# Spreading the latent norms' partition sums through the third inner tile of the value projection

## The diff under test

In weight block 0 and 1 of the value projection the products and their order are as before. The two `columns` calls behind block 0 are taken out. Inside block 1, at inner tile k = 2, each token tile's three matmuls are now followed by that tile's column of the query latent's squares and that of the key-value latent's; the last one signals VectorE. `columns` takes a list of tiles in place of a count.

```diff
-            def columns(bank, source, tiles=TT, at=0):
+            def columns(bank, source, tiles=range(TT), at=0):
 
-                for tt in range(tiles):
+                for tt in tiles:
...
                         mm = product(ps[0:n, tt, :], [t[:, k, a:a + n] for t in x1],
                                      [front(b, lo, 2, 512)[:, kk, :] for lo in (0, 1)], k == 0, k == 7)
+                        if k == 2:
+                            if tt == 0:
+                                pe.wait_ge(s_cqacc, 2)
+                                pe.wait_ge(s_kvacc, 1)
+                            columns(5, sq2, range(tt, tt + 1))
+                            col = columns(5, sqacc, range(tt, tt + 1), at=5)
+                            if tt == TT - 1:
+                                col.then_inc(s_ccol, 1)
                 mm.then_inc(f_used[b % 3], 1)
-                if c == 0:
-                    pe.wait_ge(s_cqacc, 2)
-                    pe.wait_ge(s_kvacc, 1)
-                    columns(5, sq2)
-                    columns(5, sqacc, at=5).then_inc(s_ccol, 1)
-                elif c == 1:
+                if c == 1:
...
-                    columns(4, msq[:, 0, :], 2).then_inc(n_col, 1)
+                    columns(4, msq[:, 0, :], range(2)).then_inc(n_col, 1)
```

## The computation

```python
z = rms_norm(x, g_mix) @ w_in
q_f, k_f, v_f, f_logit, c_q, c_kv, k_r = jnp.split(z, offs, axis=-1)
fox_v = v_f                                            # the value projection
logf = jax.nn.log_sigmoid(f_logit + b_f)               # the gate; summed over time later
q_m = rms_norm(c_q, g_cq) @ w_uq                       # latent norm over 384
ckv = rms_norm(c_kv, g_ckv)                            # latent norm over 256
```

## Baseline

| what | value |
|---|---|
| median of 3 runs | 834.97 us |
| profiled execution, its own time / its span | 833.26 us / 831.5 us |
| TensorE busy | 805.9 us, 97% of the span |
| VectorE / ScalarE / GpSimd busy | 66% / 48% / 39% |
| share of the chain that ended last | TensorE 88% |
| GpSimd L2159, the split of a weight block (128x1024), at 70.10 us | 2.44 us |
| VectorE L1625, gate sums (8x832), at 70.31 us | 3.10 us |
| VectorE L1629, gate sums (8x832), at 74.07 us | 1.01 us |

### Its profile

How to read it: one execution, slowest core, us unless ns; L and a number is a source line. 1 busy time by engine, 2 the same in 40 slices (tenths; PEclk the granted TensorE clock), 3 DMA queues, 4 the chain that set the end, 5 groups by cost and what they waited for, 6 DMA issues and landing times.

```text
span 831.5 us, 15894 instructions
## 1 busy us (share of the span) xinstructions
PE 805.9 (97%) x5841; PEld 764.0 (92%) x5841; DVE 546.4 (66%) x996; ACT 401.9 (48%) x740; POOL 321.0 (39%) x191
## 2 busy tenths in 40 slices
PE   6999999999999999999999999999999999999995
PEld 6987998788887999988899999999999999999995
DVE  5244466777779746457588998888989886312214
ACT  6433565666677334454365555555445555222210
POOL 2652853273311125630382333332333345443420
PEclk9999999999999999999999999999999999999998
DMA  7333432100025333330032133332222232323103
GB/s 251 108 111 96 165 98 67 60 21 26 27 76 176 117 102 115 107 108 27 21 133 84 70 102 101 101 100 71 82 100 101 101 114 70 114 71 95 45 2 114
DMA packets 26535, 75.91 MB, mean 91 GB/s; under 512 B 3040, under 2 KB 7336, under 8 KB 26344
## 3 DMA queue, kind: packets, MB, share of 16 engines
q1 hardware_dynamic: 26480, 75.16, 28.5%
HBM read 68.62 MB, written 6.53 MB: 90 GB/s over the span
## 4 chain that ended last, share of the span: by engine, by line
PE 88%; DVE 5%; issue 2%; ACT 2%; DMA 1%; POOL 1%; SPq 0%; DVEq 0%; ACTq 0%
PE ps L471 27%; PE ps L473 26%; PE ps L472 26%; PE ps L619 2%; PE ps L637 2%; PE ps L881 1%; PE ps L489 1%; DVE sqacc L1861 1%; DMA wraw<-w_front 1%; PE ps L602 1%; PE ps L497 1%; DVE hlo L1939 1%; PE ps L601 1%; POOL wlo L2159 1%; ACT whi L1062 0%
## 5 line engine op out<-in xcount | busy, mean ns | idle before, releaser
L471 PE MATMUL ps<-hhi,whi 128*128 128x288 f32 x896 | 268.2, 299 | 10.3 <-DVE hlo L1543 6.9
L472 PE MATMUL ps<-hhi,wlo 128*128 128x288 f32 x896 | 265.9, 297 | 0.0
L473 PE MATMUL ps<-hlo,whi 128*128 128x288 f32 x800 | 237.6, 297 | 0.0
L471 PEld LDWEIGHTS ps<-hhi,whi 128*128 128x128 f32 x896 | 169.9, 190 | 12.8 <-issue 8.9
L1062 ACT ACTIVATE whi<-wraw 128x1024 fp32r<-128x1024 f32 (+3 forms) x138 | 114.5, 837 | 132.9 <-PE ps L473 116.2
L472 PEld LDWEIGHTS ps<-hhi,wlo 128*128 128x128 f32 x896 | 169.7, 189 | 0.3
L473 PEld LDWEIGHTS ps<-hlo,whi 128*128 128x128 f32 x800 | 151.4, 189 | 0.0
L2299 POOL TENSOR_TENSOR wlo<-wraw,whi 128x512 fp32r<-128x512 f32 x60 | 78.6, 1325 | 153.6 <-ACT whi L1062 153.6
L2159 POOL TENSOR_TENSOR wlo<-wraw,whi 128x1024 fp32r<-128x1024 f32 (+1 forms) x32 | 77.5, 2429 | 112.8 <-ACT whi L1062 112.6
L473 PE MATMUL ps<-hidlo,whi 128*128 128x288 f32 x352 | 103.9, 295 | 0.0
L2313 POOL TENSOR_TENSOR wlo<-wraw,whi 128x1024 fp32r<-128x1024 f32 (+1 forms) x24 | 58.8, 2456 | 73.4 <-ACT whi L1062 73.4
(11 more groups left out here) (288 smaller groups left out, 1793.7 us busy)
## 6 DMA issues: line engine op xcount, KB each, us to landing
wraw<-w_ff SPq DMA_DIRECT2D x44, 512.0 KB, 4.1
wraw<-w_front SPq DMA_DIRECT2D x41, 512.0 KB, 3.7
wraw<-w_down SPq DMA_DIRECT2D x16, 512.0 KB, 3.7
wraw<-w_down SPq DMA_DIRECT2D x8, 384.0 KB, 3.1
wraw<-w_front SPq DMA_DIRECT2D x7, 384.0 KB, 3.4
xs<-x_t SPq DMA_DIRECT2D x8, 288.0 KB, 5.7
xa<-x_t SPq DMA_DIRECT2D x8, 288.0 KB, 4.9
out_y<-xb SPq DMA_DIRECT2D x16, 144.0 KB, 1.9
```

Of the source, the lines that this page charges most:

```text
L471: nc.tensor.matmul(out, lh, rh, start=start, stop=False)
L472: nc.tensor.matmul(out, ll, rh, start=False, stop=False)
L473: return nc.tensor.matmul(out, lh, rl, start=False, stop=stop)
```

## A guess before measuring

TensorE was taken to bound this stretch: the table 3.7 us later (79.4), less some 1.5 us, puts the second spread at 78 against 76.52, the clock gain swallowed; 1.5 to 2 us more, 836.6 us, range 833.0 to 840.0.

## Measured

Change in run time: +0.67%.

The changed kernel takes 838.35 us (median of 6 runs, 837.45 to 839.91), the kernel before 833.2 us in the same comparison (830.88 to 835.05). The ratio is 1.0067, with a 95% interval of 1.0047 to 1.0087: it is slower by about 5.2 us. The profiled executions have spans of 835.9 and 831.5 us.

A forecast was written before the change was run, and what follows sets the result against it.

The forecast's parts named there:

- Direction and place: At the second row spread: TensorE arrives about 75.3, waits 2.7 us for the query table, kernel 1.5 to 2 us slower.
- The clock gain: Value projection: cut sums no longer lower the clock (cost about 1.5 us); TensorE reaches second spread about 75.3, not 76.52.
- some 1.5 us may come back: Gate chain before the query table: operation slowed to 3.10 us by GpSimd's split recovers, table at 78 rather than 79.4.
- the low clock behind the wait: TensorE after waiting for the query table: the wait may bring a low clock, 1.5 us in the strongest slower case.
- likeliest sum: At the second spread: start likelier at 78 against 76.52, about 1.5 us lost; 1.5 to 2 us more expected overall.
- the worst case: Second spread: slow gate operation stays, start at 79.4 (2.9 us lost), low clock costs another 1.5 us; 839.4 us.
- slower by over 0.5%: Whole kernel: outcome class for a time more than 0.5% above the kernel before, chance 0.17.
- the class that had 0.75: Whole kernel: outcome class for a time within 0.5% of the kernel before, chance 0.75.

## Looking back

### Why the prediction was right, and where it was short

**Main cause.** The column sums are complete one inner tile later, and everything that ScalarE and VectorE do behind them in program order (square root, gate exponential and logarithm, gate sums, query table) moves back with them. TensorE can't start the second row spread before VectorE has scaled the query table, because that scaling reads the PSUM banks which the second spread overwrites; it stood 4.22 us for this. (Whether other banks for the second spread would have removed the wait was not run.) Of the 5.79 us that the profiled execution had lost at the first key product, 2.80 are the later spread and 2.99 a low clock behind the wait. With the sums still late but the table's scaling put ahead of the gate sums, the kernel took 832.09 us against 833.57 before, in place of 838.35: the whole loss goes away with this one dependence.

**Direction and place: right.** It was forecast that the sums would be ready 3.7 us later (3.6 in the trace: VectorE's first reading of them went from 60.27 to 63.86 us), that TensorE would come to the second spread at about 75.3 us (it came at 75.25) and that it would then wait. All three hold. The second spread is where the whole loss arose, as was forecast; its size was not (see below).

**The clock gain: right, and swallowed.** In the kernel before, the sums in one block of 2.15 us were followed by a granted clock of 0.50, half the full level, that is 1.2 GHz; cut into pieces of 0.36 us they were not, and the clock stayed at 1.00. From the start of the value projection TensorE needed 24.23 us to reach the second spread instead of 25.65, 1.42 us less, where 1.2 was forecast. With the cut sums at inner tile 1, where they are as early as before, the kernel took 832.76 us against 833.57, a gain that its interval (0.9976 to 1.0006) can't tell from none; in the trace TensorE ended the value projection 0.67 us sooner, and would have gained more without a wait of 0.67 us for the table.

**First step that failed: "some 1.5 us may come back".** One gate operation had been slow, 3.10 us instead of 1.01, under GpSimd's split of a weight block. The prediction said that the split would move by less than the chain, that the operation would be quicker for it, and so let the table come at 78 us. It came at 79.41. The first half holds: the split started 1.34 us later (70.10 to 71.44), the chain ran 3.6 us later. In the kernel before, ScalarE's part of the weight block had waited for TensorE; in the changed one it came straight behind ScalarE's last gate activation. The slow operation did become quick (1.01 us). What failed is that no other operation was expected to be slowed in its stead: the split now met an earlier operation of the chain, and the scan of 512 took 3.35 us, where 1.19 is its own time. With the split held until the gate sums were done, the scan took 1.19 us, the table was ready 2.2 us sooner in its chain and the kernel took 834.54 us against 833.46. So about 2.2 of the 4.22 us of waiting are this collision. The kernel before has one just as long (2.09 us) and did not wait for it, as its table came 0.78 us early even so. The Trainium skill, "SBUF — State Buffer", section "Who interferes with whom", says that a VectorE instruction with two SBUF inputs contends with a GpSimd instruction that reads SBUF, and that the second to issue blocks fully; the traces here agree, with the 2.16 us by which the scan was longer: the split ended at 74.10 us and the scan at 75.18, 1.08 us later, which is about the scan's own time.

**Second step that failed: the low clock behind the wait.** The prediction said that the wait might bring a low clock, but gave it no term in its likeliest sum; only the worst case had it, at 1.5 us, the price of the low clock of the kernel before. It came, and from the second spread to the first key product TensorE took 10.81 us instead of 7.82, so it cost 3.0 us. With the wait filled by 17 matmuls of no use the same stretch took 7.89 us at a clock of 1.00, and the kernel 836.48 us against 833.46. The Trainium skill, "TensorE: Matmul & The Clock Gate", section "What's actually happening", has the clock fall to 1.2 GHz when TensorE is idle; here it was still 1.00 in the wait (76 to 79 us) and 0.50 behind it (80 to 86 us), and 1.00 where the wait was filled.

The span grew by 4.4 us only, 1.4 less than the 5.79, since the profiled execution of the kernel before has another low clock at 380 to 420 us (0.97 and 0.95 in its two windows of 20 us, together 1.6 us of clock), which that of the changed kernel lacks. The trace with the sums cut up at inner tile 1 has such a stretch at the same place (0.95 and 0.96), the one with the table ahead of the gate sums has none. Among 21 executions of the kernel before, the slowest had a mean granted clock of 0.988 (836.50 us) and the fastest 0.997 (830.78 us), so such stretches are likely a part of its spread; what brings them stays open.

**The number.** A loss of 1.5 to 2 us was forecast, and 5.15 us were measured, more than twice as much. That 838.35 us nevertheless lies within 1.75 us of the 836.6 that were forecast, and inside the range of 833 to 840, is in part luck: the forecast was reckoned from 834.97 us, the median of three runs of the kernel before, and with six runs that median is 833.2. The measured ratio of 1.0067 (1.0047 to 1.0087) also falls in the class "slower by over 0.5%", which had been given a chance of 0.17, with a little of the interval in the class that had 0.75. Both missed terms go the same way: in the traces the spread was 2.80 us later instead of 1.5, and the low clock cost 3.0 us where the likeliest case had none. With the 1.5 us that were forecast they make up the 5.79 us of the trace. What happened is the worst case that was named (the spread at 79.4, a low clock behind the wait, 839.4 us), with the low clock at twice its price.

### What to carry to other kernels

Before small work is moved to a later place on the busiest engine, follow what other engines do with its result to the next instruction of the busiest engine that waits for it, and compare the delay with the slack there: 0.78 us of slack stood against 3.6 us of delay. If the order on the other engine puts unrelated work between the result and what is waited for, reorder that engine first; here one moved instruction gave back the whole loss. Don't count on a collision of VectorE and GpSimd going away when a chain moves: here the chain was 3.6 us and the split 1.34 us later, and the split met another operation of the chain for the same loss. Holding the split until the chain was done removed it.

### What the runs showed of the hardware that was not expected

- In three kernels the split of a weight block caught the VectorE operation that started next behind its own start, for about the same time: an 8x832 subtraction took 3.10 us instead of 1.01 in the kernel before, the 8x512 scan 3.35 instead of 1.19 in the changed one, and the 8x64 scan 2.41 instead of 0.31 with the sums at inner tile 1. The size of the operation hardly mattered: 2.09, 2.16 and 2.10 us more. Each ended behind the split, by a little less than its own time (0.87, 1.08 and 0.14 us), as if it had stood still until the split was through. With the sums at inner tile 1 the 8x512 scan had started before the split (68.12 against 68.44 us) and kept its 1.19 us; there the split took 3.07 us instead of 2.44.
- The low clock behind a wait varied in length: 3.0 us lost behind 4.22 us of idleness, 1.6 behind 2.67 (sums in one late piece) and 1.6 behind 2.06 (the split held back). Behind a wait of 0.67 us there was none. With one profile of each, whether the longer idleness makes the longer low clock, or the moment at which it begins, stays open.
- A kernel in which useless matmuls filled a wait came out faster than the same kernel without them, 1.0039 against 1.0067 of the kernel before. Their intervals overlap, so the times alone don't show it; in the traces the end of the value projection came 2.9 us sooner (36.35 against 39.26 us).
